# Thirteen seven-product blocks instead of eleven in each down projection of a two-layer decoder trunk

## The chip, the core and the metric

The kernel runs on one core of a Trainium2 chip. The metric is the device time of one execution in microseconds (us); less is better. The engines named are PE (TensorE, the matrix unit), DVE (VectorE), ACT (ScalarE), POOL (GpSimd) and SP (the engine that only issues transfers here).

## The reference, cut to what matters

Two layers, each a token mixer and a gated feed-forward block with a layer norm behind either. The change touches only the last product of the feed-forward block, `h @ w_down`, with h of 256 x 5632 and w_down of 5632 x 2048:

```python
def conv_ffn(x, w_gate, w_up, conv_w, conv_b, w_down):
    g = x @ w_gate
    u = x @ w_up
    ...
    return (jax.nn.silu(gc) * u) @ w_down
...
        y = conv_ffn(x, w_gate[l], w_up[l], conv_w[l], conv_b[l], w_down[l])
        x = layer_norm(ALPHA * x + y, ln2_g[l], ln2_b[l])
```

## The kernel before

**Tiles and halves.** All products run in float32 accuracy out of two parts: each operand is split into a high part (rounded to fp32r) and a low part (the rest), and a product is three matmuls, high by high, high by low and low by high. The down projection has four output chunks of 512 columns. Chunks 0 and 1 form its first half, chunks 2 and 3 its second. Along the 5632 rows of w_down, two tiles of 128 rows make a pair; there are 22 pairs.

**Groups.** A group is one pair of one chunk: 512 KB of weights, 12 matmuls of 512 columns (2 row tiles x 2 token tiles x 3). Groups are numbered n = 0, 1, ... through the down projection. Their weights go through a ring of six slots. SP loads group n into `raw` when PE has used group n - 6 (`load`, `wait_groups`). ACT writes the high part `whi` (`split_hi`, L717), DVE the low part `wlo` (`split_lo`, L1004), and PE multiplies.

**Sets.** For some pairs the two chunks of a half are done together, by a Strassen-Winograd scheme: seven products instead of eight, so a set is 7 x 3 = 21 matmuls, in place of two groups (24). PE runs set k right behind group `SET_AFTER[k]`. A set needs:
- its weights: two transfers of 512 KB into `sraw` (L547). SP issues them behind the load of group `SET_AFTER[k-1]` + 6, and holds each until PE has done the second and the fourth product of the set before (`LAST_READ`), since there is one buffer;
- sums of the weights, by DVE: L1206 (waits for both transfers), then L1210 and L1212 in `set_sum`;
- the high parts `shi` (ACT, L802) and the low parts `slo` (DVE, L1221) of seven factors, in three runs. Products 1 and 2 use the first run, products 3 to 5 the second, 6 and 7 the third (`RUN_OF`), and PE waits for the run of each product;
- in the first half, sums of the hidden activations ("forms"), by DVE at L1178 to L1187 (`form_sums`), ACT at L823 and DVE at L1192 and L1194 (`form_low`). The second half uses the same forms again.

**Order.** Every engine runs its own program in order. DVE walks through steps n, one `split_lo` each, and `set_steps` puts the rest at fixed steps:

```python
SUM_STEP = SET_AFTER
LOW_STEP = [a + 1 - half for (half, i), a in zip(SETS, SET_AFTER)]
...
RUNS = ((3, 5), (0, 3), (5, 7))
...
LAST_READ = (4, 2)
```

So in the first half DVE does, at step a = `SET_AFTER[k]`, L1206 and `form_low`, then the `split_lo` of step a + 1, and only then L1210, L1212 and the three L1221. In the second half all of it is at step a, with no forms. DVE's steps run some groups ahead of PE's.

**The end.** Behind the last set of a half, DVE adds the chunk and the seven product banks to the residual (`y_chunk`, `add_products` parts 0 to 2), frees the banks (`free_products`) and takes statistics. The last five groups (SKEW) run by token tile: first 6 matmuls of each of the five for tile 0, then the rest, and PE waits for `wlo` of each before its first 6. In the last layer ACT also copies six pieces of the layer-norm gain and bias into PSUM (`gain_or_bias`, L774), which needs the freed banks.

Of the kernel before, what the change touches and what calls it, by code (L numbers as in the profile page):

```python
# [19 lines left out]
D_MODEL, SEQ, DEPTH, HEAD, D_FF, TAPS = 2048, 256, 2, 128, 5632, 3  # L20
# [9 lines left out]
P = 128  # L30
TT = SEQ // P
KT = D_MODEL // P
FT = D_FF // P
# [13 lines left out]
OUT_ENDS = [OUT_STARTS[c] + OUT_LENGTHS[c] for c in range(NC_OUT)]  # L47
BASE_FFN = OUT_ENDS[-1]
BASE_DOWN = BASE_FFN + 2 * NC_FF * GC
SETS_AT = ((8, 12, 16, 20, 24, 28), (40, 43, 46, 49, 52))  # L50
SETS = [(half, i) for half in range(2) for i in range(len(SETS_AT[half]))]
SET_AFTER = [SETS_AT[half][i] for half, i in SETS]
SET_LOAD = [-1] + SET_AFTER[:-1]
HALF_GROUPS = [2 * (GD - len(a)) for a in SETS_AT]
DOWN = sum(HALF_GROUPS)
DOWN_ENDS = [HALF_GROUPS[0] // 2, HALF_GROUPS[0], HALF_GROUPS[0] + HALF_GROUPS[1] // 2, DOWN]
PREPARED = len(SETS_AT[0])
FORM_STEP = [a - 1 for a in SET_AFTER]
SUM_STEP = SET_AFTER
LOW_STEP = [a + 1 - half for (half, i), a in zip(SETS, SET_AFTER)]  # L60
PRODUCTS = ("A12", "S4", "A11", "S3", "S1", "S2", "A22")
# [26 lines left out]
LAG = 3  # L88
# [162 lines left out]

PAIRS = 2 * NC_FF
POOL_PIECE = NC_OUT - 1
GB_AT, GB_STEP = 60, 1
GAIN_BANKS, BIAS_BANKS = (4, 5, 6), (7, 0, 1)
ROWS_AT = 128
MASKS = 16 * 2
# [2 lines left out]
def program(nc, x, x_t, w_in, lb_t, a_norm_w, c_sinks, w_out, ln1_g, ln1_b, w_gate, w_up, par_t,  # L260
            w_down, ln2_g, ln2_b, c_ident, c_bias, c_level, c_rope, out):
    F32, F32R, U8 = mybir.dt.float32, mybir.dt.float32r, mybir.dt.uint8
    ACT, ALU, AX = mybir.ActivationFunctionType, mybir.AluOpType, mybir.AxisListType
    ctx = ExitStack()
    with ctx:
# [3 lines left out]
        def sem(name):  # L269
# [39 lines left out]
        arena_base = here + (ROWS_AT - here) % 1024  # L309
        ctx.enter_context(nc.sbuf_tensor("arena", [P, (arena_base - here) // 4 + FT * 2 * SEQ], F32))  # L310
        hT = nc.alloc_sbuf_tensor_at("hT", [P, FT, 2, SEQ], F32R, offset=arena_base)
        forms_end = nc.alloc_sbuf_tensor_at("forms_end", [P, 3, 2, P], F32R, offset=arena_base + FT * 2 * SEQ * 4)
        lnb1 = nc.alloc_sbuf_tensor_at("lnb1", [P, 2, D_MODEL], F32,
                                       offset=arena_base + FT * 2 * SEQ * 4 - 2 * D_MODEL * 4)
        place = [arena_base]
# [137 lines left out]
        def three_forms(pair):  # L453

            if 3 * pair + 3 <= KT:
                return forms[:, 3 * pair:3 * pair + 3, :, :]
            return forms_end[:, :, :, :]

        def operand(pair, name):

# [511 lines left out]
        def _(dve):  # L972
# [105 lines left out]
            def add_products(layer, which, first, part):  # L1078

                a, both = slice(first * CW, (first + 1) * CW), slice(first * CW, (first + 2) * CW)  # L1080
                b = slice((first + 1) * CW, (first + 2) * CW)
                tokens = lambda bank: ps[:, bank, :].unsqueeze(1).broadcast_to([P, TT, CW])
                second = xres[:, 1, both].rearrange("p (c s) -> p c s", c=2)
                if part == 0:
                    for t in range(TT):
                        wait_read(dve, layer, t, (("out", "down")[which], first))
                    dve.scalar_tensor_tensor(xres[:, :, b], xres[:, :, b], ALPHA, tokens(4), ALU.mult, ALU.add)
                    link(dve.tensor_tensor(xres[:, :, a], xres[:, :, a], tokens(4), ALU.add))
                if part == 1:
                    link(dve.tensor_tensor(second, second, tokens(6), ALU.add))  # L1090
                    link(dve.tensor_tensor(second, second, tokens(7), ALU.add))
                if part == 2:
                    link(dve.tensor_tensor(xres[:, 0, b], xres[:, 0, b], ps[:, 6, :], ALU.add))
                    link(dve.tensor_tensor(xres[:, :, b], xres[:, :, b], tokens(5), ALU.add))

            def free_products():

                for b in (4, 5, 6, 7):
                    dve.nop().then_inc(psum_free[b], 1)
# [123 lines left out]

            def set_steps(layer, n):

                for half in range(2):
                    summed = SETS_AT[half][-1] + 3
                    if n == summed:
                        y_chunk(layer, 1, 2 * half, in_banks(2 * half))
                    if n == summed + 1:  # L1230
                        add_products(layer, 1, 2 * half, 0)
                    if n == summed + 2:
                        add_products(layer, 1, 2 * half, 1)
                        chunk_stats(2 * half)
                    if n == summed + 3:
                        add_products(layer, 1, 2 * half, 2)
                        free_products()
                if n == DOWN_ENDS[1] + LAG:
                    y_chunk(layer, 1, 1, in_banks(1))
                for k in range(len(SETS)):  # L1240
                    if n == SUM_STEP[k]:
                        set_sum(layer, k, 0)
                    if k < PREPARED and n == FORM_STEP[k]:
                        form_sums(layer, k)
                    if k < PREPARED and n == FORM_STEP[k] + 1:
                        form_low(layer, k)
                    if n == LOW_STEP[k]:
                        set_sum(layer, k, 1)
                        set_low(layer, k)
# [139 lines left out]
            for layer in range(DEPTH):  # L1389
                for p in range(BASE_FFN):  # L1390
# [12 lines left out]
                    if layer > 0 and GC <= p < GC + 2 * PIECES:  # L1403
                        n = p - GC
# [3 lines left out]
                        c, t, a = n // (2 * TT), n // 2 % TT, n % 2  # L1408
# [8 lines left out]
                    for step, k in STEPS.get(p - LAG, ()):  # L1417
# [20 lines left out]
                        if step == "level" and 0 < k < LEVELS:  # L1438

                            h, b = 2 ** (k - 1), 6 + k % 2  # L1440
                            n, c0 = P // (2 * h), P + (k - 1) * P // 2
# [551 lines left out]
```

## Time and profile before

| | |
|---|---|
| median of 3 runs | 2204.06 us (2203.94 to 2204.23) |
| the profiled execution | 2204.01 us |
| its span, first to last instruction | 2202.2 us |
| busy share of PE, DVE, ACT, POOL | 99%, 72%, 49%, 11% |
| granted clock of PE | 0.999 of full speed |

The terms of a sum are counted against the profiled execution's 2204.01 us. Busy shares are means over the whole span. Whether a stage waits is seen in its own rows.

### The profile page before, as it was taken

What the parts mean: (1) busy time and instruction counts of PE and PEld (TensorE: products, weight loads), DVE (VectorE), ACT (ScalarE), POOL (GpSimd) and SP (SyncE); (2) the same over time, 40 slices, a digit from 0 to 9 for tenths busy, and PEclk for the clock granted to TensorE, in tenths of its full rate; (3) what the DMA queues carried; (4) which work ended last, traced back from release to release, by engine and by line L of the source; (5) the groups of instructions that cost most, each with busy time, mean ns of one, the idle gap of its engine ahead of it and who ended that gap; (6) DMA issues with size and microseconds to landing.
All of it is one profiled execution on the core that took longest, in us unless ns stands there. A gap on an engine that the chain in (4) does not pass through costs nothing.

```text
span 2202.2 us, 28538 instructions
## 1 busy us (share of the span) xinstructions
PE 2188.2 (99%) x11336; PEld 1876.3 (85%) x11336; DVE 1582.6 (72%) x2020; ACT 1078.9 (49%) x1351; POOL 245.3 (11%) x248
## 2 busy tenths in 40 slices
PE   9999999999999999999999999999999999999998
PEld 7888888888888888888888888888888888888886
DVE  6556688776666666887785566897866676668877
ACT  5444565444444444544454455554444444445444
POOL 1751010130000000000008410102200000000001
PEclk9999999999999999999999999999999999999999
DMA  8655575666666666666665555756666666666664
GB/s 273 200 164 163 155 237 161 185 188 188 188 190 191 191 192 211 200 201 201 214 191 167 169 158 154 244 162 186 189 190 190 188 188 190 191 212 204 197 209 173
DMA packets 207590, 420.82 MB, mean 191 GB/s; under 512 B 13024, under 2 KB 15104, under 8 KB 206432
## 3 DMA queue, kind: packets, MB, share of 16 engines
q1 hardware_dynamic: 204656, 406.37, 59.8%
q0 software_dynamic: 2368, 12.09, 1.5%
q8 instruction: 90, 1.47, 0.3%
q10 hardware_dynamic: 432, 0.52, 0.1%
q14 instruction: 44, 0.36, 0.0%
HBM read 416.84 MB, written 2.10 MB: 190 GB/s over the span
## 4 chain that ended last, share of the span: by engine, by line
PE 98%; DVE 1%; DMA 0%; ACT 0%; issue 0%; POOLq 0%; POOL 0%; SPq 0%; DVEq 0%
PE ps L1669 29%; PE ps L1673 15%; PE ps L1557 14%; PE ps L1555 14%; PE ps L1556 14%; PE ps L1736 2%; PE ps L1738 2%; PE ps L1737 2%; PE ps L1600 1%; PE ps L1845 1%; PE ps L1819 1%; PE ps L1794 1%; DMA raw<-in_w_in_dram 0%; PE ps L1714 0%; PE ps L1716 0%; PE ps L1715 0%
## 5 line engine op out<-in xcount | busy, mean ns | idle before, releaser
L1004 DVE TENSOR_TENSOR wlo<-raw,whi 128x1024 fp32r<-128x1024 f32 x711 | 893.9, 1270 | 442.6 <-ACT whi L717 436.9
L717 ACT ACTIVATE whi<-raw 128x1024 fp32r<-128x1024 f32 x711 | 741.2, 1057 | 614.9 <-DMA raw<-in_w_up_dram 210.9
L1669 PE MATMUL ps<-xT,whi 128*128 128x512 f32 x2816 | 657.3, 390 | 0.0
L1669 PEld LDWEIGHTS ps<-xT,whi 128*128 128x128 f32 x2816 | 522.4, 188 | 104.5 <-ACT qkT L738 0.4
L1673 PEld LDWEIGHTS ps<-xT,wlo 128*128 128x128 f32 x2816 | 350.5, 192 | 7.5
L1673 PE MATMUL ps<-xT,wlo 128*128 128x256 f32 x2816 | 352.8, 283 | 0.0
L1555 PE MATMUL ps<-whi,xT 128*128 128x512 f32 x872 | 349.9, 401 | 0.0
L1557 PE MATMUL ps<-whi,xT 128*128 128x512 f32 x872 | 340.5, 390 | 0.0
L1556 PE MATMUL ps<-wlo,xT 128*128 128x512 f32 x872 | 339.8, 390 | 0.0
L1555 PE MATMUL ps<-whi,hT 128*128 128x512 f32 x520 | 202.3, 389 | 0.0
L1556 PE MATMUL ps<-wlo,hT 128*128 128x512 f32 x520 | 202.3, 389 | 0.0
L1557 PE MATMUL ps<-whi,hT 128*128 128x512 f32 x520 | 202.3, 389 | 0.0
L1557 PEld LDWEIGHTS ps<-whi,xT 128*128 128x128 f32 x872 | 163.7, 188 | 35.0
L1556 PEld LDWEIGHTS ps<-wlo,xT 128*128 128x128 f32 x872 | 164.0, 188 | 32.3
L1555 PEld LDWEIGHTS ps<-whi,xT 128*128 128x128 f32 x872 | 163.9, 188 | 32.1 <-issue 0.2
L426 POOL TENSOR_TENSOR spare<-spare 128x1 f32<-128x1 f32 x6 | 5.6, 933 | 1201.5 <-PE ps L1738 1147.8
L802 ACT ACTIVATE shi<-sraw 128x1024 fp32r<-128x1024 f32 (+1 forms) x66 | 78.5, 1204 | 103.9 <-DMA sraw<-in_w_down_dram 63.6
L1557 PEld LDWEIGHTS ps<-whi,hT 128*128 128x128 f32 x520 | 97.6, 188 | 20.4
L1556 PEld LDWEIGHTS ps<-wlo,hT 128*128 128x128 f32 x520 | 97.6, 188 | 20.2
L1555 PEld LDWEIGHTS ps<-whi,hT 128*128 128x128 f32 x520 | 97.6, 188 | 20.1
L1221 DVE TENSOR_TENSOR slo<-sraw,shi 128x1024 fp32r<-128x1024 f32 (+1 forms) x66 | 88.6, 1398 | 0.8
L587 POOL TENSOR_TENSOR xres<-xres,lnb 128x512 f32<-128x512 f32 x32 | 51.7, 1615 | 317.9 <-PE ps L1673 264.6
(267 smaller groups left out, 1806.6 us busy)
## 6 DMA issues: line engine op xcount, KB each, us to landing
raw<-in_w_gate_dram SPq DMA_DIRECT2D x176, 512.0 KB, 4.0
raw<-in_w_up_dram SPq DMA_DIRECT2D x176, 512.0 KB, 3.8
raw<-in_w_in_dram SPq DMA_DIRECT2D x175, 512.0 KB, 3.7
raw<-in_w_down_dram SPq DMA_DIRECT2D x132, 512.0 KB, 3.7
raw<-in_w_out_dram SPq DMA_DIRECT2D x52, 512.0 KB, 3.7
sraw<-in_w_down_dram SPq DMA_DIRECT2D x44, 512.0 KB, 5.5
oraw<-in_w_out_dram SPq DMA_DIRECT2D x12, 512.0 KB, 5.2
xres<-in_x_dram POOLq DMA_DIRECT2D x4, 512.0 KB, 5.8
```

The source lines that it names most:

```text
L587: ins = pool.tensor_tensor(xres[:, t, cols], xres[:, t, cols], lnb1[:, a, cols], (ALU.mult, ALU.add)[a])
L717: act.activation(whi[:, s, :, :], raw[:, s, :, :], ACT.Copy).then_inc(hi_done, 1)
L802: act.activation(shi[:, slots, :], sraw[:, slots, :], ACT.Copy).then_inc(set_hi, 1)
L1004: dve.tensor_tensor(wlo[:, s, :, :], raw[:, s, :, :], whi[:, s, :, :].bitcast(F32), ALU.subtract)\
L1221: dve.tensor_tensor(slo[:, slots, :], sraw[:, slots, :], shi[:, slots, :].bitcast(F32), ALU.subtract).then_inc(set_lo, 1)
L1555: pe.matmul(ps[:, bank, :], hi, whi[:, s, kk, :], start=start and kk == 0, stop=False)
L1556: pe.matmul(ps[:, bank, :], hi, wlo[:, s, kk, :], start=False, stop=False)
L1557: ins = pe.matmul(ps[:, bank, :], lo, whi[:, s, kk, :], start=False, stop=stop and kk == GK - 1)
L1669: return pe.matmul(ps[:, bank, :], whi[:, s, kk, m * P:(m + 1) * P], xT[:, kt, :, :].rearrange("p a s -> p (a s)"), start=kt == 0, stop=kt ...
L1673: return pe.matmul(ps[:, bank, 0:SEQ], wlo[:, s, kk, m * P:(m + 1) * P], xT[:, kt, 0, :], start=False, stop=False, skip_group_check=True)
L1736: pe.matmul(ps[:, bank, :], hi, shi[:, s, :], start=fresh, stop=False)
L1737: pe.matmul(ps[:, bank, :], hi, slo[:, s, :], start=False, stop=False)
```

## The change

The sets stand behind groups 7, 10, 13, 16, 19, 22, 26 in the first half and 37, 40, 43, 46, 49, 52 in the second (before: 8, 12, 16, 20, 24, 28 and 40, 43, 46, 49, 52). The down projection has 62 groups (before: 66). The sums behind the last set of each half, and the gain and bias pieces (two a step from step 59, before one a step from step 60), are at new steps. The forms of the seventh pair need 3072 more bytes in each partition; they come out of the scratch that POOL's own transfers use for their descriptors, which goes from 16384 bytes to 8192.

```diff
-SETS_AT = ((8, 12, 16, 20, 24, 28), (40, 43, 46, 49, 52))
+SETS_AT = ((7, 10, 13, 16, 19, 22, 26), (37, 40, 43, 46, 49, 52))
...
-FORM_STEP = [a - 1 for a in SET_AFTER]
+FORM_STEP = (6, 9, 12, 15, 18, 21, 25)
+SUMS_AT = ((29, (30, 31, 32), 31), (56, (56, 57, 58), 58))
+BEHIND_AT = 34
 SUM_STEP = SET_AFTER
 LOW_STEP = [a + 1 - half for (half, i), a in zip(SETS, SET_AFTER)]
...
-GB_AT, GB_STEP = 60, 1
+GB_AT, GB_STEP = 59, 2
...
-        forms_end = nc.alloc_sbuf_tensor_at("forms_end", [P, 3, 2, P], F32R, offset=arena_base + FT * 2 * SEQ * 4)
+        forms_end = nc.alloc_sbuf_tensor_at("forms_end", [P, 3 * (PREPARED - KT // 3), 2, P], F32R, offset=arena_base + FT * 2 * SEQ * 4)
...
-            return forms_end[:, :, :, :]
+            return forms_end[:, 3 * (pair - KT // 3):3 * (pair - KT // 3) + 3, :, :]
...
-                for half in range(2):
-                    summed = SETS_AT[half][-1] + 3
-                    if n == summed:
+                for half, (first, parts_at, stats_at) in enumerate(SUMS_AT):
+                    if n == first:
                         y_chunk(layer, 1, 2 * half, in_banks(2 * half))
-                    if n == summed + 1:
-                        add_products(layer, 1, 2 * half, 0)
-                    if n == summed + 2:
-                        add_products(layer, 1, 2 * half, 1)
+                    for part in range(3):
+                        if n == parts_at[part]:
+                            add_products(layer, 1, 2 * half, part)
+                    if n == parts_at[2]:
+                        free_products()
+                    if n == stats_at:
                         chunk_stats(2 * half)
-                    if n == summed + 3:
-                        add_products(layer, 1, 2 * half, 2)
-                        free_products()
-                if n == DOWN_ENDS[1] + LAG:
+                if n == BEHIND_AT:
                     y_chunk(layer, 1, 1, in_banks(1))
...
-    nc = _bacc.Bacc("TRN2", target_bir_lowering=False, num_devices=1)
+    nc = _bacc.Bacc("TRN2", target_bir_lowering=False, num_devices=1, dynamic_dma_scratch_size=8192)
```

Line numbers behind the table of constants are 2 higher in the changed kernel. First, DVE's program between two sets in the first half, before; the rows begin behind the last L1221 of one set and end in the sums of the next:

```order
L1004 TENSOR_TENSOR wlo<-raw,whi 128x1024 x2
L1178 TENSOR_TENSOR hsum<-hT 128x512
L1182 TENSOR_TENSOR hform<-hsum 128x128
L1183 TENSOR_TENSOR hform<-hsum 128x128
L1185 TENSOR_TENSOR hform<-hform,hsum 128x128
L1187 TENSOR_TENSOR hform<-hsum,hform 128x128
L1004 TENSOR_TENSOR wlo<-raw,whi 128x1024
L1206 TENSOR_TENSOR sraw<-sraw 128x2x512
L1192 TENSOR_TENSOR forms<-hform,forms 128x3x128
L1194 TENSOR_TENSOR hT<-hform,hT 128x128
L1004 TENSOR_TENSOR wlo<-raw,whi 128x1024
L1210 TENSOR_TENSOR sraw<-sraw 128x512
```

The same place on DVE in the changed kernel:

```order
L1006 TENSOR_TENSOR wlo<-raw,whi 128x1024
L1180 TENSOR_TENSOR hsum<-hT 128x512
L1184 TENSOR_TENSOR hform<-hsum 128x128
L1185 TENSOR_TENSOR hform<-hsum 128x128
L1187 TENSOR_TENSOR hform<-hform,hsum 128x128
L1189 TENSOR_TENSOR hform<-hsum,hform 128x128
L1006 TENSOR_TENSOR wlo<-raw,whi 128x1024
L1208 TENSOR_TENSOR sraw<-sraw 128x2x512
L1194 TENSOR_TENSOR forms<-hform,forms 128x3x128
L1196 TENSOR_TENSOR hT<-hform,hT 128x128
L1006 TENSOR_TENSOR wlo<-raw,whi 128x1024
L1212 TENSOR_TENSOR sraw<-sraw 128x512
```

One of the two `split_lo` ahead of the forms is gone; from L1206 (now L1208) on, nothing has moved. Second, DVE behind the last set of a layer, before, from the chunk's addition (L1069) through the products' (L1087 to L1094) to the last groups:

```order
L1004 TENSOR_TENSOR wlo<-raw,whi 128x1024 x3
L1069 SCALAR_TENSOR_TENSOR xres<-xres,ps 128x512 x2
L1004 TENSOR_TENSOR wlo<-raw,whi 128x1024
L1087 SCALAR_TENSOR_TENSOR xres<-xres,ps 128x2x512
L1088 TENSOR_TENSOR xres<-xres,ps 128x2x512
L1004 TENSOR_TENSOR wlo<-raw,whi 128x1024
L1090 TENSOR_TENSOR xres<-xres,ps 128x1024
L1091 TENSOR_TENSOR xres<-xres,ps 128x1024
L1105 BN_STATS stats<-xres 128x6 x2
L1004 TENSOR_TENSOR wlo<-raw,whi 128x1024
L1093 TENSOR_TENSOR xres<-xres,ps 128x512
L1094 TENSOR_TENSOR xres<-xres,ps 128x2x512
```

The same stretch on DVE in the changed kernel:

```order
L1006 TENSOR_TENSOR wlo<-raw,whi 128x1024 x4
L1071 SCALAR_TENSOR_TENSOR xres<-xres,ps 128x512 x2
L1089 SCALAR_TENSOR_TENSOR xres<-xres,ps 128x2x512
L1090 TENSOR_TENSOR xres<-xres,ps 128x2x512
L1006 TENSOR_TENSOR wlo<-raw,whi 128x1024
L1092 TENSOR_TENSOR xres<-xres,ps 128x1024
L1093 TENSOR_TENSOR xres<-xres,ps 128x1024
L1006 TENSOR_TENSOR wlo<-raw,whi 128x1024
L1095 TENSOR_TENSOR xres<-xres,ps 128x512
L1096 TENSOR_TENSOR xres<-xres,ps 128x2x512
L1107 BN_STATS stats<-xres 128x6 x2
L1006 TENSOR_TENSOR wlo<-raw,whi 128x1024 x4
```

The fourth `split_lo` (step 56) stands ahead of the additions instead of among them, and the statistics behind them. What follows is the `split_lo` of groups 59, 60 and 61, now the last three of the layer, and one of the next. Third, ACT at the end of the last layer in the changed kernel (before: eight L717, then one L774 behind each of the last six):

```order
L719 ACTIVATE whi<-raw 128x1024 x7
L776 ACTIVATE ps<-mix 128x512 x2
L719 ACTIVATE whi<-raw 128x1024
L776 ACTIVATE ps<-mix 128x512 x2
L719 ACTIVATE whi<-raw 128x1024
L776 ACTIVATE ps<-mix 128x512 x2
```

The gain and bias pieces now stand, in twos, behind the high parts of groups 59, 60 and 61.

## Rows read from the trace of the kernel before

**Rows 1.** The page: the span, and the shares of the chain that ended last.
```profile
span 2202.2 us, 28538 instructions
...
PE 98%; DVE 1%; DMA 0%; ACT 0%; issue 0%; POOLq 0%; POOL 0%; SPq 0%; DVEq 0%
```

**Rows 2.** Stage table, the sets of the first half: window, busy us (count), PEclk, DMA, GB/s.
```profile
887.00:974.00 87.00, 87.00 (x385) 72.03 (x385) 73.55 (x91) 46.71 (x51) 0.00 (x0) 1.00 0.66 203
```

**Rows 3.** Timeline of PE: first matmul of a set, first behind it. Start, length.
```profile
921.49 0.39 PE L1736 MATMUL ps<-shi,hT 128*128 128x512 f32 x1
...
926.25 0.39 PE L1555 MATMUL ps<-whi,hT 128*128 128x512 f32 x1
```

**Rows 4.** Timeline of SP: transfers for sets, first halves of layer 0 and 1.
```profile
891.76 1.70 SPq L547 DMA_DIRECT2D sraw<-in_w_down_dram  x2
...
923.04 1.70 SPq L547 DMA_DIRECT2D sraw<-in_w_down_dram  x2
...
2049.62 1.70 SPq L547 DMA_DIRECT2D sraw<-in_w_down_dram  x2
```

**Rows 5.** Timeline of DVE, first halves: weights' sums and low parts; idle before in brackets.
```profile
887.03 4.03 DVE L1221 TENSOR_TENSOR slo<-sraw,shi 128x1024 fp32r<-128x1024 f32 x3
...
898.75 1.23 DVE L1206 TENSOR_TENSOR sraw<-sraw 128x1024 f32<-128x1024 f32 x1 [2.63 <-DMA sraw<-in_w_down_dram]
...
929.74 1.22 DVE L1206 TENSOR_TENSOR sraw<-sraw 128x1024 f32<-128x1024 f32 x1 [2.42 <-DMA sraw<-in_w_down_dram]
...
931.55 1.22 DVE L1004 TENSOR_TENSOR wlo<-raw,whi 128x1024 fp32r<-128x1024 f32 x1
932.69 0.68 DVE L1210 TENSOR_TENSOR sraw<-sraw 128x512 f32<-128x512 f32 x1
...
934.13 4.03 DVE L1221 TENSOR_TENSOR slo<-sraw,shi 128x1024 fp32r<-128x1024 f32 x3
...
2056.53 1.23 DVE L1206 TENSOR_TENSOR sraw<-sraw 128x1024 f32<-128x1024 f32 x1 [2.30 <-DMA sraw<-in_w_down_dram]
```

**Rows 6.** Groups by line, shapes apart: low part of a set's second run.
```profile
L1221 DVE TENSOR_TENSOR slo<-sraw,shi 128x1536 fp32r<-128x1536 f32 x22 | 38.5, 1751 | 0.0
```

**Rows 7.** Timeline of ACT and PE at the program's start: a wait and its end.
```profile
11.37 1.06 ACT L717 ACTIVATE whi<-raw 128x1024 fp32r<-128x1024 f32 x1 [0.79 <-DMA raw<-in_w_in_dram]
...
12.57 0.47 PE L1600 MATMUL ps<-whi,xT 128*128 128x512 f32 x1 [0.59 <-ACT whi L717]
```

**Rows 8.** Timeline of DVE, second half of layer 0: the same two steps.
```profile
1039.68 1.23 DVE L1206 TENSOR_TENSOR sraw<-sraw 128x1024 f32<-128x1024 f32 x1 [2.42 <-DMA sraw<-in_w_down_dram]
...
1042.40 4.03 DVE L1221 TENSOR_TENSOR slo<-sraw,shi 128x1024 fp32r<-128x1024 f32 x3
```

**Rows 9.** Timeline of PE: the first matmul behind the last set, either layer.
```profile
1062.25 0.39 PE L1555 MATMUL ps<-whi,hT 128*128 128x512 f32 x1
...
2157.56 0.39 PE L1555 MATMUL ps<-whi,hT 128*128 128x512 f32 x1
```

**Rows 10.** Timeline of DVE behind the last set, either layer.
```profile
1062.87 1.28 DVE L1069 SCALAR_TENSOR_TENSOR xres<-xres,ps 128x512 f32<-128x512 f32 x2
...
2158.00 1.28 DVE L1069 SCALAR_TENSOR_TENSOR xres<-xres,ps 128x512 f32<-128x512 f32 x2
...
2166.36 1.29 DVE L1105 BATCH_NORM_STATS2 stats<-xres 128x6 f32<-128x512 f32 x2
...
2169.53 1.22 DVE L1094 TENSOR_TENSOR xres<-xres,ps 128x1024 f32<-128x1024 f32 x1
```

**Rows 11.** Timeline of ACT behind the last set of the last layer.
```profile
2168.50 2.25 ACT L717 ACTIVATE whi<-raw 128x1024 fp32r<-128x1024 f32 x2 [10.73 <-DMA raw<-in_w_down_dram]
2170.93 0.60 ACT L774 ACTIVATE ps<-mix 128x512 f32<-128x512 f32 x1 [0.18 <-DVEq L1099]
```

**Rows 12.** The page: transfers by source with median us to landing; POOL's queue.
```profile
q0 software_dynamic: 2368, 12.09, 1.5%
...
raw<-in_w_down_dram SPq DMA_DIRECT2D x132, 512.0 KB, 3.7
...
sraw<-in_w_down_dram SPq DMA_DIRECT2D x44, 512.0 KB, 5.5
```

## The prediction

> **What bounds the kernel now.** I read four views, in this order. The page first: the chain that ended last is PE for 98% of a span of 2202.2 us [rows 1], so the time changes by what PE's own work loses and by what PE waits. The table by stages next: in the 87 us that hold the sets of layer 0's first half PE is busy for all 87.00, at full clock, while DVE is busy for 73.55, an average of 85% [rows 2]. PE never waits there, yet DVE is near enough that its order matters. Then the timelines of PE, SP and DVE around one set, since a set is a chain through all three. A set takes PE from 921.49 to 926.25, 4.76 us for 21 matmuls, 0.2267 us each [rows 3]; so a group of 12 is 2.72 us. Last, the timelines of the end of both layers.
>
> The chain of one set in the first half reads like this. The set before starts at 921.49 [rows 3]; SP issues the next weights at 923.04 [rows 4], 1.55 us later, when the second product is through. DVE has finished its other work and sits idle for 2.42 us until the second transfer lands; L1206 starts at 929.74, 6.70 us behind the issue. The low parts L1221 start at 934.13 [rows 5], 4.39 us after L1206, because `form_low`, a `split_lo` (931.55) and two sums stand between. The first run takes 1.22 us more, as any DVE operation here on 1024 elements. What a wait costs PE beyond that I take from the one clean wait of the trace: ACT ends at 12.43, PE's matmul starts at 12.57, 0.14 us [rows 7]. So the next set could start 1.55 + 6.70 + 4.39 + 1.22 + 0.14 = 14.00 us after the start of this one. Before, sets are four groups apart: 4 x 2.72 + 4.76 = 15.64 us. The slack is 1.64 us, and nothing waits.
>
> **The change part by part.**
>
> *Matmuls removed.* Two more sets a layer, each 21 matmuls in place of 24: 6 a layer, 12 in all, 12 x 0.2267 = 2.72 us less on PE, which is the path. This is the whole gain. There are no waits in the stage that the change could also remove.
>
> *Sets three groups apart in the first half.* Start to start is now 57 x 0.2267 = 12.92 us for five of the six intervals (7, 10, 13, 16, 19, 22); the last, 22 to 26, stays at 15.64. DVE's new order drops one `split_lo`, but ahead of L1206, where DVE was idle anyway for 2.42 us and would now be idle for about 1; L1206 to L1221 is unchanged. So the chain above stays, and 14.00 is more than 12.92: PE waits. There are ten such waits of DVE, five in either layer's first half. The first is 898.75 - 891.76 = 6.99 us from issue to L1206, the last 2056.53 - 2049.62 = 6.91 [rows 4, 5]; they lie between 6.43 and 7.28, with a mean of 6.73 in layer 0 and 7.08 in layer 1. First product late: 1.55 + 6.73 + 5.61 + 0.14 - 12.92 = 1.11 us in layer 0, 1.46 in layer 1. Then the third product waits again. It needs the second run, which is 1.75 us long [rows 6] with 0.08 of overlap, so it ends 1.67 after the first, while products 1 and 2 give PE only 1.36: 0.31 us. This one also pushes the fourth product, at which the second transfer is released, so it adds to every interval. Per interval 1.42 and 1.77 us; five each: 7.1 + 8.85 = 15.95 us. Once PE is late, DVE is not the limit: its work between two sets is the old 15.64 less 2.42 of idle less one `split_lo` (1.14 from start to start), 12.1 us, below 14.3. Behind DVE's L1221 stand two `split_lo` and the forms, but PE asks for those groups only after the set, 4.76 us later, so no second wait grows there.
>
> *First set, now behind group 7.* DVE's L1221 started at 887.03 [rows 5] for a set that began at 890.21 (891.76 less 1.55), so the first run ended 1.96 us early. The set is one group, 2.72 us, earlier; its DVE chain has one `split_lo` less ahead of it, 1.14, and `hidden_lo` in the same order. Slack 1.96 - 2.72 + 1.14 = 0.4 us: no cost, with 0.3 a layer as the upper bound.
>
> *Second half.* Its spacing was three groups already. L1206 to L1221 is 2.72 us there (1039.68 to 1042.40) [rows 8], since nothing stands between: 1.55 + 6.7 + 2.72 + 1.22 + 0.14 = 12.33, below 12.92. The added set there has its weights loaded long before. No cost. The middle sums move with the sets, three groups behind the last one as before, and cost nothing for the same reason: PE needs the freed banks only at group 30 and at the set behind 37.
>
> *The end of each layer.* Behind the last set PE had 13 groups, now it has 9, of which the last five are by token tile. Counted from the end of that set, PE needs `wlo` of 57 at 4 x 2.72 = 10.88, 58 at 12.24, 59 at 13.60, 60 at 14.96 and 61 at 16.32 us. DVE's additions ran from 2158.00 to 2169.53 + 1.22 = 2170.75, 12.75 us [rows 10], including the `split_lo` of 56, 57 and 58. The order of these is new, the sum is the same. So the low part of 59 is done at 2158.00 + 12.75 + 1.22 = 2171.97 in layer 1, 14.41 us behind the set's end at 2157.56 [rows 9], and at 14.59 in layer 0 (1062.87 against 1062.25). PE is late by 14.59 + 0.14 - 13.60 = 1.13 and 0.95 us. 60 and 61 follow on DVE every 1.14 us, faster than PE's 1.36, and wait no more in layer 0. In layer 1 ACT comes in: it has the high part of 59 at 2169.5, then waits for the freed banks [rows 11], now free at 2169.43 (2170.75 less the statistics, 1.3). Two copies of 0.55, the high part of 60, two copies, the high part of 61 end near 2173.9; DVE's low part of 61 near 2175.2, 17.6 us behind the set. PE, already 0.95 late, wants it at 17.28: 0.48 us more with the 0.14. Ends: 1.13 + 0.95 + 0.48 = 2.56 us. Bounds: 1.4 (no restart cost, ACT hidden) and 4 (one more wait of that kind in each layer).
>
> *Forms of the seventh pair.* One more block of forms a layer, on DVE and ACT ahead of L1206, inside the 12.1 us above. *Halved scratch.* POOL's queue carries 2368 packets in the whole run, 148 for each of 16 engines [rows 12]; none is on the path. Nothing.
>
> **Sum.** 2204.01 - 2.72 + 15.95 + 2.56 = 2219.8 us; the median of the runs is 0.05 above the profiled execution, so 2219.9.
>
> **The landing, row against rule.** The whole case hangs on when the set's weights land. The page's median is 5.5 us from issue to landing for these transfers, 3.7 for the lone loads of the same size [rows 12], and with the second issue some 1.3 us behind the first that fits L1206's 6.4 to 7.3. The Trainium skill (DMA: Bandwidth & Descriptors, Anatomy of one DMA) gives about 2.0 us plus bytes over 436 GB/s, fitted for transfers that POOL issues; for two of 512 KB together that would be an estimate of 4.4 us from the first issue. By that rule the next set could start at 1.55 + 4.4 + 5.61 + 0.14 = 11.7 us, there would be no wait in the first half, and the sum would be 2204.01 - 2.72 + 2.56 = 2203.9. The trace does not agree: no transfer for a set of those ten was in before 6.43 us.
>
> **The rivals.** *No waits between the sets* (0.08). The loads land sooner than before, for instance because PE's new rhythm leaves the queue emptier. It needs the second transfer in 12.92 - 5.61 - 0.14 - 1.55 = 5.62 us behind the first issue, and 5.3 for the third product. A lone load's 3.7 us [rows 12] behind the second issue would give 5.0. Against it: fewer transfers than before would have to share the queues, and more do (five in 12.92 us instead of six in 15.64, 0.387 against 0.384 a us). Then 2201.3 with no end waits, 2203.9 with them; not slower in the sense of this kernel's measurement. *Part of the waits* (0.05): landings near 6.0 us, 0.7 an interval, 2204.0 + 7 - 0.2 = 2211. *The ring falls behind as well* (0.04): the late set releases its two transfers late, and the loads of groups queued behind them on SP reach ACT late too; each 1 us in ten intervals is 10 us, 2230. Against it: SP's loads stand 6 groups ahead of use. *The halved scratch holds back POOL's transfers* (0.01): the layer-norm rows for ACT's six copies come some 5 us late in the last layer, 3 us on PE, 2223.
>
> **How the numbers follow.** The forecast, waits at ten intervals and both ends, has 0.82. Its own span: every landing at 6.43 and no restart cost gives 0.98 an interval, 9.8 + 1.4 - 2.7 = +8.5, 2212.5; every landing at 7.28 gives 1.97, 19.7 + 4 - 2.7 = +21, 2225. The range takes in the rival with part of the waits: 2209 to 2226. This kernel's measurement tells about 0.2% (4.4 us) from no change. Slower by more than that: the forecast and the last three rivals, 0.91. Within it: most of the first rival, 0.07. Faster would need 1.7 us beyond the matmuls removed and no wait to come from is there, 0.02.
>
> **What would show it.** In the changed kernel's waits of PE there should be ten of 1.1 to 1.5 us on the first product of a set, for `slo` (L1223), ten of about 0.3 on the third, and one or two of 0.5 to 1.1 on the low part of group 59 or 61 in each layer. SP's issues for sets should be 14.3 and 14.7 us apart in the first halves and 12.92 in the second. DVE should still be idle ahead of L1208 for the transfer; if it is not, DVE's work and not the landing is the limit. The prediction is wrong if L1208 starts less than 5.6 us behind the issue.

## The result and the profile after

The changed kernel takes 2217.35 us (median of 6 runs, 2214.73 to 2217.56), the kernel before 2204.55 us on the same chip (2203.94 to 2205.46). The ratio is 1.0056, with a 95% interval of 1.0046 to 1.0065: slower by 0.56%, 12.8 us. The prediction was 2219.9 us.

The page of the changed kernel, the rows that answer to [rows 1] and [rows 12]:

```profile
span 2215.6 us, 28560 instructions
...
q0 software_dynamic: 2368, 12.09, 1.5%
...
PE 91%; DVE 5%; DMA 4%; ACT 0%; issue 0%; POOLq 0%; POOL 0%; SPq 0%; DVEq 0%; ACTq 0%
...
sraw<-in_w_down_dram SPq DMA_DIRECT2D x52, 512.0 KB, 5.3
```

The chain that ended last is PE for 91% only, against 98%. The rest of it now runs over DVE and the transfers into `sraw`.

The table by stages: window, busy us (count) of PE, its weight loads, DVE, ACT and POOL, granted clock, share and rate of the DMA engines. The rows are the first half of layer 0, its second half and its end:

```profile
887.00:978.00 91.00, 88.41 (x378) 69.83 (x377) 80.12 (x102) 49.24 (x55) 0.00 (x0) 1.00 0.63 192
978.00:1063.00 85.00, 85.00 (x376) 70.09 (x376) 68.69 (x66) 37.05 (x36) 0.00 (x0) 1.00 0.65 201
1077.00:1097.00 20.00, 18.35 (x81) 14.85 (x81) 18.34 (x18) 6.36 (x7) 1.64 (x3) 1.00 0.57 210
```

In [rows 2] PE was busy in all of the 87 us. Now 2.6 of 91 us are missing in the first half (visible gaps only), none in the second half, 1.65 at the end (a matmul that only starts late leaves no gap there). The clock is full in all three. The waits of PE (us in total, times, longest) name the two places; two of the ten on `slo` are at the first set of a layer:

```profile
PE ps L1736 <- DVE slo L1223: 5.7, 10, 1.0
PE ps L1555 <- DVE wlo L1006: 2.6, 2, 1.7
```

SP's issues for the sets in layer 0's first half stood 15.64 us apart [rows 4]. Now (start, us):

```profile
889.45 2.01 SPq L549 DMA_DIRECT2D sraw<-in_w_down_dram  x2
...
903.84 1.96 SPq L549 DMA_DIRECT2D sraw<-in_w_down_dram  x2
...
917.28 1.95 SPq L549 DMA_DIRECT2D sraw<-in_w_down_dram  x2
```

With the next three they are 14.39, 13.44, 13.84, 13.88 and 13.70 us apart, mean 13.85, where PE's own work is 12.92. In layer 1 the mean is 13.98; in layer 0's second half 12.92 to 13.02. DVE's timeline, against [rows 5]:

```profile
896.42 1.23 DVE L1208 TENSOR_TENSOR sraw<-sraw 128x1024 f32<-128x1024 f32 x1 [2.04 <-DMA sraw<-in_w_down_dram]
...
900.81 4.03 DVE L1223 TENSOR_TENSOR slo<-sraw,shi 128x1024 fp32r<-128x1024 f32 x3
...
909.86 1.23 DVE L1208 TENSOR_TENSOR sraw<-sraw 128x1024 f32<-128x1024 f32 x1 [1.09 <-DMA sraw<-in_w_down_dram]
```

DVE sits idle for 1.1 to 2.0 us and waits for the transfer, so it is not short of time. From L1208 to L1223 it is 4.39 us as before. PE's timeline at the second set:

```profile
902.18 0.47 PE L1736 MATMUL ps<-shi,hT 128*128 128x512 f32 x1 [0.90 <-DVE slo L1223]
902.49 0.39 PE L1737 MATMUL ps<-slo,hT 128*128 128x512 f32 x1
...
903.41 0.40 PE L1738 MATMUL ps<-shi,forms 128*128 128x512 f32 x1
903.76 0.51 PE L1736 MATMUL ps<-shi,hT 128*128 128x512 f32 x1
```

The first run of the low parts ends at 900.81 + 1.22 = 902.03; PE starts 0.15 us later, 1.05 us behind its own pace. The third product (903.76) comes 1.58 us after the first instead of 1.36.

**Where the 13.4 us are** (span 2215.6 less 2202.2), read as how far PE's starts lie behind an unbroken row of matmuls:

| | us |
|---|---|
| 12 matmuls fewer | -2.72 |
| ten intervals of three groups, 4.91 and 5.58 | +10.5 |
| first set of either layer, at SP's issue, 0.78 and 0.89 | +1.67 |
| the second halves, 0.19 and 0.52 | +0.71 |
| ends of the layers, 1.95 and 1.61 | +3.56 |
| this execution came to layer 0's down projection earlier | -0.37 |

The sum is 13.3; 0.1 us is not placed.

### The profile page after: what moved, and what is told of

It is laid out like the page before. It is cut to its first block, busy times and chain, and to the rows that moved or that the text cites. A ratio compares the mean times of both kernels' runs of the same rounds, so it can differ in the third digit from the quotient of the medians.

```text
span 2215.6 us, 28560 instructions
## 1 busy us (share of the span) xinstructions
PE 2192.9 (99%) x11324; PEld 1871.3 (84%) x11324; DVE 1601.2 (72%) x2050; ACT 1084.5 (49%) x1359; POOL 247.0 (11%) x248
## 4 chain that ended last, share of the span: by engine, by line
PE 91%; DVE 5%; DMA 4%; ACT 0%; issue 0%; POOLq 0%; POOL 0%; SPq 0%; DVEq 0%; ACTq 0%
PE ps L1669 29%; PE ps L1673 15%; PE ps L1555 12%; PE ps L1557 12%; PE ps L1556 12%; DMA sraw<-in_w_down_dram 2%; PE ps L1736 2%; PE ps L1738 2%; PE ps L1737 2%; DVE wlo L1006 1%; DMA raw<-in_w_down_dram 1%; PE ps L1600 1%; DVE slo L1223 1%; PE ps L1845 1%; DVE sraw L1208 1%; PE ps L1819 1%
## 5 line engine op out<-in xcount | busy, mean ns | idle before, releaser
L1006 DVE TENSOR_TENSOR wlo<-raw,whi 128x1024 fp32r<-128x1024 f32 x703 | 883.8, 1269 | 437.0 <-ACT whi L719 432.6
L719 ACT ACTIVATE whi<-raw 128x1024 fp32r<-128x1024 f32 x703 | 732.9, 1057 | 605.6 <-DMA raw<-in_w_up_dram 215.3
L1555 PE MATMUL ps<-whi,hT 128*128 128x512 f32 x488 | 190.2, 390 | 2.7 <-DVE wlo L1006 2.6
L1556 PE MATMUL ps<-wlo,hT 128*128 128x512 f32 x488 | 189.9, 389 | 0.0
L1557 PE MATMUL ps<-whi,hT 128*128 128x512 f32 x488 | 189.8, 389 | 0.0
L804 ACT ACTIVATE shi<-sraw 128x1024 fp32r<-128x1024 f32 (+1 forms) x78 | 92.7, 1203 | 115.5 <-DMA sraw<-in_w_down_dram 63.4
L1555 PEld LDWEIGHTS ps<-whi,hT 128*128 128x128 f32 x488 | 91.6, 188 | 22.8 <-DVE wlo L1006 3.9
L1557 PEld LDWEIGHTS ps<-whi,hT 128*128 128x128 f32 x488 | 91.6, 188 | 19.1
L1556 PEld LDWEIGHTS ps<-wlo,hT 128*128 128x128 f32 x488 | 91.6, 188 | 18.9
L1223 DVE TENSOR_TENSOR slo<-sraw,shi 128x1024 fp32r<-128x1024 f32 (+1 forms) x78 | 104.7, 1398 | 0.9
```

The source lines that it names most:

```text
L719: act.activation(whi[:, s, :, :], raw[:, s, :, :], ACT.Copy).then_inc(hi_done, 1)
L804: act.activation(shi[:, slots, :], sraw[:, slots, :], ACT.Copy).then_inc(set_hi, 1)
L1006: dve.tensor_tensor(wlo[:, s, :, :], raw[:, s, :, :], whi[:, s, :, :].bitcast(F32), ALU.subtract)\
L1223: dve.tensor_tensor(slo[:, slots, :], sraw[:, slots, :], shi[:, slots, :].bitcast(F32), ALU.subtract).then_inc(set_lo, 1)
L1555: pe.matmul(ps[:, bank, :], hi, whi[:, s, kk, :], start=start and kk == 0, stop=False)
L1556: pe.matmul(ps[:, bank, :], hi, wlo[:, s, kk, :], start=False, stop=False)
```

## The experiments

My theory: PE waits for the chain of one set, from SP's issue through the landing and DVE's work behind it to the first low part. Its length sets the interval, wherever that is above 12.92 us. The rivals: DVE has too much to do in three groups; the loads' bytes or the halved scratch do it; and at the ends, ACT's or POOL's transfers rather than DVE's order. Times are medians; the kernel before ran at 2204.84 to 2204.97 us in all these batches.

**Spacing alone.** The kernel before, with three groups between its first-half sets:

```diff
-SETS_AT = ((8, 12, 16, 20, 24, 28), (40, 43, 46, 49, 52))
+SETS_AT = ((8, 11, 14, 17, 20, 28), (40, 43, 46, 49, 52))
```

> The kernel before, with as many sets as before, but those of the first half behind groups 8, 11, 14, 17, 20 and 28: four intervals of three groups a layer, no matmul less, nothing at the ends. Theory: the spacing alone makes the waits, 8 intervals of about 0.93 us: 2204.8 + 7.4 = 2212 us. Rival, the waits come from the seventh set or from what the change did elsewhere: 2205.

2215.19 us, ratio 1.0047 [1.0034, 1.0059]. SP's issues in layer 0:

```profile
891.89 1.70 SPq L547 DMA_DIRECT2D sraw<-in_w_down_dram  x2
...
906.10 1.96 SPq L547 DMA_DIRECT2D sraw<-in_w_down_dram  x2
...
919.61 1.97 SPq L547 DMA_DIRECT2D sraw<-in_w_down_dram  x2
```

14.21, 13.51, 14.60 and 13.58 us apart. No set, no form and no byte was added, the scratch is the old one and the ends are untouched: the spacing makes the loss of the first half by itself. The rival of a loss that comes with the new sets fell. It cost more than the 2212 expected. In the profiled execution (2216.96 us) the second set of layer 1 alone cost 6.3 us: its weights were 8.91 us from issue to L1206, so PE began 3.3 us late, and it then ran slowly. PE's first matmul there, and the same columns as in the stage table:

```profile
2006.68 0.76 PE L1736 MATMUL ps<-shi,hT 128*128 128x512 f32 x1 [3.14 <-DVE slo L1221]
...
2006.60:2012.70 6.10, 6.02 (x14) 4.79 (x15) 6.03 (x9) 2.20 (x4) 0.00 (x0) 0.50 0.27 88
```

PE had been idle for 3.14 us; then the granted clock was 0.50, the lower of its two levels (1.2 and 2.4 GHz), for 6.1 us, and matmuls started 0.43 us apart instead of 0.23. Inside this set PE lost another 3.0 us. Why that transfer took so long is open.

**Order on DVE, three ways.** The sums and low parts directly behind the landing, ahead of the next `split_lo`:

```diff
-LOW_STEP = [a + 1 - half for (half, i), a in zip(SETS, SET_AFTER)]
+LOW_STEP = list(SET_AFTER)
```

> The changed kernel with the first half's low parts one step earlier, so that no split_lo stands between L1208 and the first L1223 (DVE does the same work, in another order). Landing-chain theory: the way from the landing to PE's first product is 1.14 us shorter; intervals of 13.85 us come to 12.71, under 12.92, and the wait at the first set (0.7 and 0.8 us) goes too. Of the 12.5 us lost around the first halves' sets some 11 to 12 come back: 2205 to 2207 us. Rival, DVE has too much work between two sets three groups apart: no work is removed, so 2217, unchanged.

2208.9 us, 1.0018 [1.0009, 1.0027], with DVE's amount of work unchanged. That is 2 us above the expectation: the way from L1208 to L1223 is 1.13 us shorter, but the landings came 0.43 later than in the changed kernel. The forms a step earlier, ahead of the landing:

```diff
-FORM_STEP = (6, 9, 12, 15, 18, 21, 25)
+FORM_STEP = (5, 8, 11, 14, 17, 20, 24)
```

> The changed kernel with the forms' sums and low parts one step earlier, so that form_low (0.67 us) stands ahead of L1208 and no longer behind it; DVE's work is the same. Landing-chain theory: each of the ten intervals loses 0.67 us, from 13.85 to 13.18, so about 0.3 of wait is left in each, and the first set's wait shrinks by up to 0.67: 7 to 8 us come back, 2209 to 2211 us. Rival, too much DVE work: 2217, unchanged.

2213.74 us, 1.0037 [1.0023, 1.0051], less of a gain than expected. Both edits together:

> Both moves of the two kernels before. Landing-chain theory: L1208 to L1223 is 2.7 us as in the second half, no set of the first halves waits; only the ends (3.6 us) are left of the loss: 2217.4 - 12.5 = 2204.9 us. Rival, too much DVE work: above 2215.

2206.47 us, 1.0010 [1.0001, 1.0019], where 2204.9 was expected. SP's issues in layer 0 are back at the pace of PE's own work (in layer 1 they are 13.06 apart on average):

```profile
889.25 1.70 SPq L549 DMA_DIRECT2D sraw<-in_w_down_dram  x2
...
902.17 1.73 SPq L549 DMA_DIRECT2D sraw<-in_w_down_dram  x2
...
915.11 1.70 SPq L549 DMA_DIRECT2D sraw<-in_w_down_dram  x2
```

In this trace PE still loses 1.9 us at the sets of both layers, mostly in layer 1, and 3.9 at the two ends.

The four orders side by side, means of the five intervals of layer 0, in us. The chain is start to issue, plus issue to L1208, plus L1208 to L1223, plus 1.22 and 0.14:

| | to issue | to L1208 | to L1223 | chain | interval seen |
|---|---|---|---|---|---|
| changed kernel | 1.66 | 6.43 | 4.39 | 13.84 | 13.85 |
| forms earlier | 1.63 | 6.63 | 3.72 | 13.34 | 13.47 |
| sums and low parts earlier | 1.6 | 6.86 | 3.26 | 13.1 | 13.25 |
| both | 1.55 | 6.83 | 2.71 | 12.45 | 12.92 (PE's own) |

The interval follows the chain until the chain is shorter than PE's work; in between it stays about 0.15 above the chain, since in some intervals the set comes in time and PE loses only 0.2 to 0.35 us at the third product. That the same work in another order takes 10.9 us of the loss away speaks against the rival that DVE has too much to do. It also tells why the second edit gave 3.6 us only: it shortens the chain by 0.67, not by the whole forms, and the landing came 0.2 later.

**A later second transfer.** The second transfer of a set is held for the sixth product instead of the fourth:

```diff
-                                sp.wait_ge(set_used, PER_SET * (set_count(layer, k) - 2) + LAST_READ[kk])
+                                sp.wait_ge(set_used, PER_SET * (set_count(layer, k) - 2) + (6, 2)[kk])
```

> The changed kernel with the second transfer of a set held back until the sixth product instead of the fourth, 1.36 us later. If the landing follows the second issue, as the prediction's third-product term assumed: 1.3 us more in each of ten intervals, and about 0.8 in each of ten in the second halves, where 0.6 is slack: plus 20 us, 2237. If the landing is set mostly by the bytes since the first issue and only a lone load's 3.7 us bounds it behind the second: 0.6 us more in each first-half interval, none in the second: 2223. Rival, DVE's work is the limit and the landing is hidden: 2217, unchanged.

2224.55 us, 1.0089 [1.0075, 1.0103]. SP and DVE at the second set:

```profile
904.47 3.32 SPq L549 DMA_DIRECT2D sraw<-in_w_down_dram  x2
```

```profile
910.83 1.23 DVE L1208 TENSOR_TENSOR sraw<-sraw 128x1024 f32<-128x1024 f32 x1 [1.42 <-DMA sraw<-in_w_down_dram]
```

The two issues now take 3.32 us instead of 1.96, but L1208 starts 6.79 us behind the first on average, against 6.43. So 1.36 us of delay on the second moved the landing by 0.36, as the theory of bytes and a lone load expected, and the one by which the landing follows the second issue fell. One issue of SP takes 0.37, so the second starts 2.95 behind the first and L1208 is 3.8 us behind it, close to the 3.7 of a lone load [rows 12]. One thing came out against that theory: it had no cost in the second halves, and PE lost 1.45 and 1.1 us there, against 0.19 and 0.52 in the changed kernel, with L1208 7.2 to 7.6 us behind the issue. In the changed kernel the same count gives 6.43 - 1.59 = 4.8. The Trainium skill (DMA: Bandwidth & Descriptors, Anatomy of one DMA) gives 2.0 us plus bytes over 436 GB/s, fitted for transfers that POOL issues, an estimate of 3.2 us for one load of this size; the trace, with 3.8, does not reach it even there.

**The scratch alone.** The kernel before with 8192 bytes:

```diff
-    nc = _bacc.Bacc("TRN2", target_bir_lowering=False, num_devices=1)
+    nc = _bacc.Bacc("TRN2", target_bir_lowering=False, num_devices=1, dynamic_dma_scratch_size=8192)
```

> The kernel before with only POOL's scratch halved to 8192 bytes. Nothing of its own should wait: 2204.8 us, within 0.5. Rival: POOL's transfers are held back, and with them the layer-norm rows at the ends; then POOL's issues stand apart and the time is 2206 or more.

2205.24 us, 1.0001 [0.9992, 1.0010]: nothing.

**The second half alone.** The kernel before with a set behind group 37:

```diff
-SETS_AT = ((8, 12, 16, 20, 24, 28), (40, 43, 46, 49, 52))
+SETS_AT = ((8, 12, 16, 20, 24, 28), (37, 40, 43, 46, 49, 52))
-GB_AT, GB_STEP = 60, 1
+GB_AT, GB_STEP = 61, 2
```

> The kernel before with one more set in the second half alone (behind group 37; 64 groups; gain and bias pieces two a step from step 61). No set of a first half is three groups from the next, and 11 groups stand behind the last set. Theory: only the matmuls change, 6 fewer, 1.36 us: 2203.4 us, no wait of PE for slo or wlo. Rival, any further set costs more than its matmuls give back (extra DVE and DMA work): above 2205.

2203.88 us, 0.9996 [0.9988, 1.0005]. Six matmuls are 1.36 us; 1.0 was seen, within what this measurement tells from nothing. PE waits visibly for a set once, for 0.2 us, but by its starts it lost 0.4 us in layer 0's second half and 0.8 in layer 1's. The trace of the kernel with the halved scratch, which has the old second half, lost 0.6 and 0.4 there, and the trace of the kernel before none. So these losses differ from execution to execution, and that the added set costs nothing of its own is not shown; it costs little.

**The ends.** First I moved the additions and the statistics to later steps, in the changed kernel:

```diff
-SUMS_AT = ((29, (30, 31, 32), 31), (56, (56, 57, 58), 58))
+SUMS_AT = ((29, (30, 31, 32), 31), (56, (57, 58, 59), 61))
-GB_AT, GB_STEP = 59, 2
+GB_AT, GB_STEP = 61, 6
```

> The changed kernel with only the end of each layer rearranged: the three parts of the products' additions at steps 57, 58 and 59 and the statistics at 61 (before 56, 57, 58 and 58), so that DVE's low part of group 59 stands ahead of the last part and of the statistics, 1.9 and 1.3 us; ACT's six gain and bias pieces behind the high part of group 61. Theory: PE's waits at groups 59 and 61 (with what follows them 3.6 us in both layers) go, 2213.8 us. Rival, the loads of the last groups land late because of the layer-norm rows that POOL loads at the same time: the order on DVE does not matter, 2217.

2218.24 us, 1.0061 [1.0047, 1.0075]: no gain, my expectation fell. PE at the end of layer 0:

```profile
1092.18 0.50 PE L1555 MATMUL ps<-whi,hT 128*128 128x512 f32 x1 [0.45 <-DVE wlo L1006]
...
1095.68 0.50 PE L1555 MATMUL ps<-whi,hT 128*128 128x512 f32 x1 [1.85 <-DVE wlo L1006]
```

The long wait went from group 59 to group 60. With the two edits of the first half it did no better:

> The rearranged end together with the low parts and the forms one step earlier. Theory: both losses gone, 2206.5 less 3.5 us, 2203.0 us, and at best the old time less the 2.7 us of matmuls, 2202. Rival, the two kinds of wait cover each other: 2205 or above.

2206.59 us, 1.0012 [1.0003, 1.0020], where 2203.0 was expected, with PE 1.42 and 1.34 us late at group 60 of the two layers. ACT, behind the last set of layer 0, shows what I had not counted:

```profile
1083.24 1.06 ACT L719 ACTIVATE whi<-raw 128x1024 fp32r<-128x1024 f32 x1 [10.01 <-DMA raw<-in_w_down_dram]
```

This is the high part of group 59, whose load SP issued at 1075.72: 7.5 us to the start of ACT, where a lone load takes 3.7. POOL, freed by the last product of the last set, issued its two layer-norm rows 2.15 and 1.56 us ahead of that load, 1 MB each at their destination:

```profile
1073.57 0.59 POOL L694 DMA_DIRECT2D mix<-in_ln_g_dram  x1
1074.16 0.53 POOL L695 DMA_DIRECT2D mix<-in_ln_b_dram  x1
```

Two kernels tell DVE's order from POOL's loads. One has the two edits of the first half, keeps the additions where the changed kernel has them, and moves the statistics alone:

```diff
-SUMS_AT = ((29, (30, 31, 32), 31), (56, (56, 57, 58), 58))
+SUMS_AT = ((29, (30, 31, 32), 31), (56, (56, 57, 58), 61))
```

> The kernel with low parts and forms one step earlier, and of the end only the statistics moved, behind the low part of group 61. The first rearrangement of the end put group 59's low part ahead and PE then waited for group 60's: DVE idled 1.57 us for the load of 59, and the additions came behind. Here the additions fill that idle time. Theory: the low part of 59 ends 14.0 us behind the last set instead of 15.4, the wait is about 0.5 instead of 1.8 us in layer 0, and as much less in layer 1: 2206.5 - 2.4 = 2204.1 us. Rival, the landing of 59 bounds and nothing of DVE's order helps: 2206.5.

2205.42 us, 1.0002 [0.9993, 1.0011], where 2204.1 was expected. PE in layer 0 and then layer 1:

```profile
1086.73 0.50 PE L1555 MATMUL ps<-whi,hT 128*128 128x512 f32 x1 [0.44 <-DVE wlo L1006]
```

```profile
2182.23 0.50 PE L1555 MATMUL ps<-whi,hT 128*128 128x512 f32 x1 [0.42 <-DVE wlo L1006]
...
2184.10 0.50 PE L1555 MATMUL ps<-whi,hT 128*128 128x512 f32 x1 [0.20 <-DVE wlo L1006]
...
2186.09 0.50 PE L1555 MATMUL ps<-whi,hT 128*128 128x512 f32 x1 [0.33 <-DVE wlo L1006]
```

0.60 us late in layer 0, where it was 1.75 with the two edits alone, and 1.72 in layer 1 by the third wait. There ACT makes its gain and bias copies ahead of the high parts of groups 60 and 61, and DVE waits for them:

```profile
2180.69 1.12 ACT L776 ACTIVATE ps<-mix 128x512 f32<-128x512 f32 x2 [1.03 <-DVEq L1101]
...
2184.81 1.23 DVE L1006 TENSOR_TENSOR wlo<-raw,whi 128x1024 fp32r<-128x1024 f32 x1 [0.77 <-ACT whi L719]
```

So in layer 1 ACT's place is the next limit. The other holds POOL's loads of layer 0, in the kernel with all the edits, until PE has used group 56:

```diff
+                if layer == 0:
+                    wait_groups(pool, layer, BASE_DOWN + 57)
```

> The kernel with all three rearrangements (2206.6 us), and in layer 0 POOL's load of the layer-norm rows held back until PE has used group 56. If that load (2 MB) is what makes the weights of group 59 land 7.7 us behind their issue, they land in about 4 there, DVE's idle time ahead of group 59 goes, and the wait of 1.4 us in layer 0 goes with it; layer 1 keeps its 1.3: 2205.2 us. Rival, the landing of 59 is late for another reason: ACT still waits some 10 us for it and PE 1.4, 2206.6.

2205.37 us, 1.0002 [0.9994, 1.0011]. ACT's high part of group 59, issued at 1077.05:

```profile
1080.65 1.06 ACT L721 ACTIVATE whi<-raw 128x1024 fp32r<-128x1024 f32 x1 [6.07 <-DMA raw<-in_w_down_dram]
```

3.6 us instead of 7.5, and layer 0's wait is gone, while layer 1's, untouched, is 1.49. So with the later additions the late landing made layer 0's wait. In the order of the changed kernel DVE's additions and statistics are the later of the two.

**Sets further from the end.** The two edits of the first half, and the second half two groups earlier:

```diff
-SETS_AT = ((7, 10, 13, 16, 19, 22, 26), (37, 40, 43, 46, 49, 52))
+SETS_AT = ((7, 10, 13, 16, 19, 22, 26), (35, 38, 41, 44, 47, 50))
-SUMS_AT = ((29, (30, 31, 32), 31), (56, (56, 57, 58), 58))
+SUMS_AT = ((29, (30, 31, 32), 31), (53, (54, 55, 56), 55))
```

> All thirteen sets, low parts and forms one step earlier, and the second half's sets two groups earlier (35, 38, ... 50), so that 11 groups stand behind the last instead of 9, with the sums at the end at the same distance from it as before the change. Theory: no wait between sets and none at the ends, the old time less 12 matmuls: 2204.8 - 2.7 = 2202.1 us, with at most 0.5 of small waits. Rival, the end's waits come with the thirteen sets and not with the distance: 2206.

2203.46 us, 0.9993 [0.9985, 1.0002]. PE waits for no `wlo` at either end, and once for a set:

```profile
PE ps L1736 <- DVE slo L1223: 0.7, 1, 0.7
```

This is the fastest kernel with thirteen sets, 14 us below the changed one, 1.4 above the 2202.1 expected. In its trace one landing of 8.25 us in layer 0's second half cost PE 1.3 us. Against the kernel before it is 1.5 us faster, and the interval does not exclude none.

## Why the prediction was right, and which terms were off

**The mechanism.** Right, shown by the spacing alone, by the four orders and by DVE's idle time ahead of L1208. PE was late at every set that stands three groups behind another in the first halves, and lost 0.71 us in all in the second halves, where the forecast had none. The rivals fell: no landing came near the 5.62 us behind the issue that no waits would need (the shortest was 6.02), the ring of `raw` did not fall behind, and the scratch costs nothing. The one with part of the waits had its direction right: landings were 0.4 us shorter on average, not 0.9.

**Matmuls.** -2.72 us for twelve: one half of it (1.36) was measured alone as 1.0, with an interval that takes in both 1.36 and none: not contradicted, and not shown.

**The ten intervals.** Predicted 15.95 us, measured 10.5. Three numbers make the difference. Issue to L1208 was 6.43 and 6.57 us on average, where I took 6.73 and 7.08: 5 x 0.30 + 5 x 0.51 = 4.05 us less. The 0.31 us of the third product did not add to the interval: I held that it pushes the second transfer and so the landing, and the later second transfer showed that the landing moves by about a quarter of such a delay; 3.1 us less. Start to issue was 1.66 instead of 1.55, since the matmuls behind a wait start more slowly: 1.1 us more. 15.95 - 4.05 - 3.1 + 1.1 = 9.9, which is the sum of the ten intervals of SP (10.0) less the 64.6 of PE's work in each layer; about 0.25 a layer more is lost inside the last late set. The step that failed is the one from PE's third product to the next landing; the landing itself was only mis-sized. PE's starts show it from the other side: the ten first products came 6.3 us late in sum, 0.16 to 1.15 each, where I had forecast 1.1 to 1.5 each and 12.85 in sum; inside the ten sets PE lost 3.6, where I had 3.1. What is lost inside a set shortens the wait at the next one, and I had added the two. The time stayed in the forecast's own span of 2212.5 to 2225, and that it came within 3 us of the forecast is in part luck: 5.5 us too much here and 3.4 too little at the first sets, the second halves and the ends.

**The first set.** Predicted at no cost out of 0.4 us of slack; PE was 0.68 and 0.80 us late at its first product, 0.78 and 0.89 by SP's issue. DVE in layer 0, the high part of group 6 late:

```profile
877.50 1.23 DVE L1006 TENSOR_TENSOR wlo<-raw,whi 128x1024 fp32r<-128x1024 f32 x1 [1.27 <-ACT whi L719]
```

The same `split_lo` started at 876.63 in the kernel before, and this stage began 0.37 later there. DVE has no other idle time from here to L1223 at 886.42. Against the stage's start the `split_lo` is 0.87 + 0.37 = 1.24 us late; the kernel before lost 0.24 of that at its next `split_lo`, and about 0.1 elsewhere, so L1223 is 0.90 later than the forecast's order gives. That turns 0.4 of slack into 0.5 of lateness, and with the 0.14 of a restart, which I had left out here, 0.66 of the 0.68 are found. So the slack I read off one trace hung on when a load of the ring landed, which I had not counted as part of the chain. With the forms earlier PE was still 0.68 late in layer 0, with the low parts earlier not at all.

**The ends.** Predicted 1.13, 0.95 and 0.48 us, 2.56 in all; measured 1.95 in layer 0 and 1.61 in layer 1. DVE and PE in layer 0:

```profile
1079.17 1.27 DVE L1071 SCALAR_TENSOR_TENSOR xres<-xres,ps 128x512 f32<-128x512 f32 x2
...
1090.09 1.29 DVE L1107 BATCH_NORM_STATS2 stats<-xres 128x6 f32<-128x512 f32 x2 [0.43 <-DVE xres L1096]
1091.41 4.63 DVE L1006 TENSOR_TENSOR wlo<-raw,whi 128x1024 fp32r<-128x1024 f32 x4
```

```profile
1092.69 0.50 PE L1555 MATMUL ps<-whi,hT 128*128 128x512 f32 x1 [1.65 <-DVE wlo L1006]
```

The last set ended at 1077.28, and the low part of group 59 ends at 1091.41 + 1.22 = 1092.63, 15.35 us behind it instead of 14.59. DVE's additions began 1.89 us behind the set, where I took 0.62 from [rows 9, 10], because the `split_lo` of step 56 now stands ahead of them; that is one of 1.14 less among them, so 0.13 later in sum. Behind the last addition and the freeing of the banks DVE is idle for 0.43 us. The kernel before had the same 0.43 at this place, ahead of a `split_lo`:

```profile
1076.05 4.63 DVE L1004 TENSOR_TENSOR wlo<-raw,whi 128x1024 fp32r<-128x1024 f32 x4 [0.43 <-DVE xres L1094]
```

So it is no cost of the new order; my 12.75 us for the additions left it out. The last 0.2 is at L1089, which starts 1.38 us behind L1071, where a `split_lo` used to start 1.20 behind. Layer 1 had 1.09 + 0.23, against 0.95 + 0.48 in the forecast, and 0.3 of slow restarts. The first of these agrees in part by luck: the additions began 0.73 us later behind the set than before, with one `split_lo` of 1.14 less among them, and the omitted 0.43 and 0.2 make up the difference.

**Open.** Why a set's weights take between 6.0 and 7.3 us to land in the changed kernel, interval by interval, was not settled, nor the rare long ones (8.25 and 8.91 us) in other runs. The means of layer 0 are 6.83 and 6.86 in the two kernels whose PE waits least, and 6.43 in the changed one; that a pausing PE leaves the queues emptier fits this, but no run held everything else fixed.

## What to carry to other kernels

When repeated blocks are put closer together, add up the whole chain from the issue of a block's load to its first use, with everything that stands in program order behind the landing, and compare that with the new interval; an engine's busy share does not show it. If the chain is the longer one, move independent work ahead of the wait, or keep it behind what the next engine needs: here two lines of step numbers gave 10.9 of 12.8 us back. At the end of a stage, count what other engines load there once the last block frees them, and keep the last block far enough away.

## What the runs showed of the hardware

- Of two loads of 512 KB issued 1.6 us apart, the second is in use 4.8 us behind its issue; issued 2.95 us apart, 3.8 us. Holding back the second one by 1.36 us cost 0.36 (means of five intervals).
- With two loads of 1 MB each, issued by POOL about 2 us ahead, a load of 512 KB took 7.5 us from issue to use; with these held back, 3.6.
- Behind a wait PE does not go on at its old pace at once: the first six matmuls take 1.23 us from the first start to the sixth (902.18 to 903.41) instead of 1.13, so each wait costs 0.1 us beyond its own length, at full clock. Behind 3.14 us of idle PE the granted clock was 0.50 for 6.1 us and matmuls were 0.43 us apart.
- Behind DVE's last addition and the four instructions that free the banks, the next operation starts 0.43 us after the addition's end, in both kernels, whether it reads the sum (L1107) or not (`split_lo`). Which of the two causes it was not separated.
